# Three weight blocks loaded and split row by row beside x, and a halo fold moved ahead of the first query, in an eight-core two-layer trunk

**Profiler page.** How to read it: one execution, slowest core, us unless ns; L and a number is a source line. 1 busy time by engine, 2 the same in 40 slices (tenths; PEclk the granted TensorE clock), 3 DMA queues, 4 the chain that set the end, 5 groups by cost and what they waited for, 6 DMA issues and landing times.

```text
span 365.7 us, 6159 instructions; the slowest of 8 cores (362.5 to 365.7 us)
## 1 busy us (share of the span) xinstructions
PE 350.7 (96%) x2042; PEld 289.0 (79%) x2042; DVE 254.0 (69%) x484; ACT 201.1 (55%) x318; POOL 9.3 (3%) x17
## 2 busy tenths in 40 slices
PE   6699999999999999999999999999999989999993
PEld 6488798987888889888888888898787865587772
DVE  2489479796886685578649647867469647797653
ACT  3594656647726634472645257364375338666742
POOL 2100220000000000000000000000000010000000
PEclk9989999999999999999999999999999999999998
DMA  7996163211311320131113013113306999950001
GB/s 163 282 325 221 58 201 115 75 43 59 115 59 58 110 65 0 59 115 60 38 57 135 4 58 116 59 55 119 116 3 203 316 313 337 290 209 2 0 2 57
DMA packets 12014, 42.72 MB, mean 117 GB/s; under 512 B 1248, under 2 KB 1520, under 8 KB 11856
## 3 DMA queue, kind: packets, MB, share of 16 engines
q1 hardware_dynamic: 11232, 39.35, 33.4%
q0 software_dynamic: 752, 2.99, 2.5%
HBM read 41.81 MB, written 0.52 MB: 116 GB/s over the span
## 4 chain that ended last, share of the span: by engine, by line
PE 88%; DVE 3%; DMA 3%; issue 2%; ACT 1%; SPq 1%; DVEq 0%; ACTq 0%
PE ps L457 17%; PE ps L459 16%; PE ps L458 16%; PE ps L481 7%; PE ps L568 5%; PE ps L514 4%; PE ps L742 4%; PE ps L482 3%; DMA x_raw<-x_t 3%; PE ps L532 2%; PE ps L504 2%; PE ps L468 2%; PE ps L778 1%; PE ps L542 1%; PE ps L830 1%
## 5 line engine op out<-in xcount | busy, mean ns | idle before, releaser
L457 PE MATMUL ps<-h,w_hi 128*128 128x512 f32 x224 | 90.0, 402 | 0.0
L459 PE MATMUL ps<-h,w_lo 128*128 128x512 f32 x224 | 87.6, 391 | 0.0
L458 PE MATMUL ps<-h,w_hi 128*128 128x512 f32 x224 | 87.3, 390 | 0.0
L459 PEld LDWEIGHTS ps<-h,w_lo 128*128 128x128 f32 x224 | 42.1, 188 | 9.0
L457 PEld LDWEIGHTS ps<-h,w_hi 128*128 128x128 f32 x224 | 42.1, 188 | 8.5 <-issue 0.2
L458 PEld LDWEIGHTS ps<-h,w_hi 128*128 128x128 f32 x224 | 42.2, 188 | 8.2 <-issue 0.2
L1254 DVE TENSOR_TENSOR w_lo<-raw,w_hi 128x1024 fp32r<-128x1024 f32 x33 | 39.8, 1220 | 2.2 <-ACT w_hi L916 2.0
L481 PE MATMUL ps<-h,w_hi 128*128 128x384 f32 x128 | 38.7, 369 | 0.2 <-issue 0.2
L916 ACT CAST w_hi<-raw 128x1024 fp32r<-128x1024 f32 x34 | 35.1, 1039 | 1.5 <-PE ps L459 1.5
L482 PE MATMUL ps<-h,w_lo 128*128 128x192 f32 x128 | 32.1, 251 | 0.0
L1353 DVE TENSOR_TENSOR fs<-ps,rstd 128x1024 f32<-128x1024 f32 x8 | 9.8, 1224 | 23.9 <-PE ps L459 19.6
(11 more groups left out here) (263 smaller groups left out, 644.2 us busy)
## 6 DMA issues: line engine op xcount, KB each, us to landing
raw<-weights SPq DMA_DIRECT2D x38, 512.0 KB, 3.8
w_q<-weights SPq DMA_DIRECT2D x4, 1024.0 KB, 11.7
x_raw<-x_t SPq DMA_DIRECT2D x7, 512.0 KB, 11.4
raw<-weights SPq DMA_DIRECT2D x1, 2048.0 KB, 10.9
w_gate_late<-weights SPq DMA_DIRECT2D x1, 2048.0 KB, 23.2
w_out<-weights SPq DMA_DIRECT2D x1, 2048.0 KB, 29.7
w_q<-weights SPq DMA_DIRECT2D x1, 2048.0 KB, 15.4
raw<-weights SPq DMA_DIRECT2D x1, 1024.0 KB, 14.7
```

What stands on the lines that cost most here:

```text
L457: pe.matmul(dst, w[0], v[0], start=start, stop=False)
L458: pe.matmul(dst, w[0], v[1], start=False, stop=False)
L459: return pe.matmul(dst, w[1], v[0], start=False, stop=stop)
```

**Timings so far.**

| | before |
|---|---|
| median of 3 runs | 366.45 us |
| the profiled execution's own time | 367.27 us |
| its span on the slowest core (core 4) | 365.7 us |
| spans of the eight cores | 362.5 to 365.7 us |
| granted TensorE clock, mean of each core | 0.992 to 0.999 |
| TensorE matmul busy | 350.7 us (96%) |
| VectorE busy | 254.0 us (69%) |
| ScalarE busy | 201.1 us (55%) |
| chain that ended last | TensorE 88%, VectorE 3%, DMA 3% |

**Reference program.**

```python
def rmsnorm(x, gain):
    y = xf * lax.rsqrt(jnp.mean(xf * xf, axis=-1, keepdims=True) + RMS_EPS)
    return y * gain

def hgrn2_mixer(h, w_in, lower_bound, gn_gain, w_out):
    proj = h @ w_in                       # (1024, 1024) @ (1024, 4096)
    q_raw, f_raw, i_raw, gate = jnp.split(proj, 4, axis=-1)
    q, v = silu(q_raw), i_raw
    log_f = logaddexp(log(lb), log1p(-lb) + log_sigmoid(f_raw))
    k = (1.0 - lb) * sigmoid(-f_raw)
    b = cumsum(log_f) within chunks of 64
    ...
    o = rmsnorm_per_head(o_inter + o_intra) * gn_gain
    return (o * silu(gate)) @ w_out

for layer in range(2):
    h = rmsnorm(x, norm_pre[layer])
    y = hgrn2_mixer(h, ...) if layer == 0 else swa_sink_mixer(h, ...)
    x = x + rmsnorm(y, norm_post[layer])
```

**Patch.** Blocks 0, 1 and 2 are all loaded and split by groups of rows (rows 0, 1, 2-3, 4-5, 6-7), each group ahead of its rows of x; rows 0 and 1 of x come in two halves of tokens each. TensorE multiplies all three blocks as the rows arrive; in the last row it finishes one block after the other, and the mean stands in row 6. Six more warm-up matmuls. ScalarE, not VectorE, copies the halo out, and the fold stands ahead of the first query row. On VectorE one low part (i of head 1) goes ahead of the forget gate's take. The block's first-group semaphores are replaced by one count for each kind.

```diff
-EARLY_BLOCKS = 2
-EARLY_ROWS = 2
+EARLY_BLOCKS = 3
+ROW_GROUPS = ((0, 1), (1, 2), (2, 4), (4, 6), (6, KB))
+HALVED_ROWS = 2
...
-WARM_UP_FIRST = 13
+WARM_UP_FIRST = 19
...
-            load_x(0, S.first_tokens_loaded, TOKEN_HALVES[0])
-            sp.dma_start(raw[:, 0:EARLY_BLOCKS, FIRST], weights[0:EARLY_BLOCKS, :, FIRST].rearrange("n p c -> p n c"))\
-                .then_inc(S.first_loaded, 16)
-            load_x(0, x_loaded[0], TOKEN_HALVES[1])
-            load_x(1, x_loaded[1])
-            for n in range(EARLY_BLOCKS):
-                sp.dma_start(raw[:, n, REST], weights[n, :, REST]).then_inc(raw_loaded[n], 16)
-            for k in range(2, KB):
-                load_x(k, x_loaded[k])
+            for g, (first, end) in enumerate(ROW_GROUPS):
+                c = row_columns(g)
+                sp.dma_start(raw[:, 0:EARLY_BLOCKS, c], weights[0:EARLY_BLOCKS, :, c].rearrange("n p c -> p n c"))\
+                    .then_inc(rows_loaded[g], 16)
+                for k in range(first, end):
+                    if k < HALVED_ROWS:
+                        load_x(k, half_loaded[k], TOKEN_HALVES[0])
+                    load_x(k, x_loaded[k], TOKEN_HALVES[1] if k < HALVED_ROWS else slice(0, T))
...
-            for k in range(KB):
-                for v_part, w_part in ((0, 0), (1, 0), (0, 1)):
-...
-            pe.wait_ge(*low_ready(BLK["f", 1]))
-            project_all(BLK["f", 1], turn_ps, 0, range(4))
-...
-            project_all(BLK["f", 1], turn_ps, 0, range(4, KB))
-            project_all(BLK["f", 1], turn_ps, 1).then_inc(S.block_used, 1)
+            early = (proj[0], proj[1], turn_ps)
+
+            def early_pass(k, n, half, v_part, w_part):
+                c = TOKEN_HALVES[half]
+                pe.wait_ge(S.rows_lo if w_part else S.rows_hi, group_of(k) + 1)
+                pe.wait_ge(S.x_lo if v_part else S.x_hi, parts_of_x(k, half))
+                return pe.matmul(early[n][:, c], part(col_blocks(n), ALL, k)[w_part], h[:, v_part, k, c],
+                                 start=k == 0 and not v_part and not w_part, stop=k == KB - 1 and w_part == 1)
...
+            for k in range(KB - 1):
+                if k < HALVED_ROWS:
+                    order = [(half, *parts[i]) for half in range(2) for i in range(3)]
+                else:
+                    order = [(half, *parts[i]) for i in range(3) for half in range(2)]
+                for half, v_part, w_part in order:
+                    if k == KB - 2 and (half, w_part) == (0, 1):
+                        x_mean()
+                    for n in range(EARLY_BLOCKS):
+                        early_pass(k, n, half, v_part, w_part)
+            for n in range(EARLY_BLOCKS):
+                for v_part, w_part in parts:
+                    for half in range(2):
+                        last = early_pass(KB - 1, n, half, v_part, w_part)
+                last.then_inc(S.block_used, 1)
...
-            queries_by_token(0)
-            queries_by_token(1)
             pe.wait_ge(S.halo_taken, 2)
             pe.wait_ge(S.cols_set, 5)
             for k in range(KB):
                 last = pe.matmul(halo_ps[:, k * CHUNK:(k + 1) * CHUNK], halo_parts[:, k * P:(k + 1) * P], fold[:],
                                  start=True, stop=True)
             last.then_inc(S.halo_folded, 1)
+            queries_by_token(0)
+            queries_by_token(1)
...
+            def rows_high(g):
+                act.wait_ge(rows_loaded[g], 16)
+                c = row_columns(g)
+                a.copy(w_hi[:, 0:EARLY_BLOCKS, c], raw[:, 0:EARLY_BLOCKS, c]).then_inc(S.rows_hi, 1)
+
+            for k in range(KB):
+                if k == ROW_GROUPS[group_of(k)][0]:
+                    rows_high(group_of(k))
...
+            def take_halo(g):
+                act.wait_ge(S.block_used, BLK_OUT_A + 7 + g)
+                a.copy(halo_parts[:, g * HALF:(g + 1) * HALF], ps[:, 2 + g, :]).then_inc(S.halo_taken, 1)
...
+            def rows_low(g):
+                dve.wait_ge(S.rows_hi, g + 1)
+                c = row_columns(g)
+                v.tensor_tensor(w_lo[:, 0:EARLY_BLOCKS, c], raw[:, 0:EARLY_BLOCKS, c],
+                                w_hi[:, 0:EARLY_BLOCKS, c].bitcast(F32), ALU.subtract).then_inc(S.rows_lo, 1)
...
+            low(BLK["i", 1])
             take_gates(1)
-            low(BLK["i", 1])
```

More of the change, by code:

```diff
@@ L80, in low_on_vector @@
     return n >= BLK_OUT_A or A_ORDER[n] != ("g", 0)
-DVE_BLOCKS = [n for n in range(BLK_Q) if low_on_vector(n)]
-POOL_BLOCKS = [n for n in range(BLK_Q) if not low_on_vector(n)]
+DVE_BLOCKS = [n for n in range(EARLY_BLOCKS, BLK_Q) if low_on_vector(n)]
+POOL_BLOCKS = [n for n in range(EARLY_BLOCKS, BLK_Q) if not low_on_vector(n)]
 Z_B = 0
@@ L262, in build @@
         bound_exped bound_step
-        first_tokens_loaded first_loaded first_hi first_lo x_hi x_lo x_squared x_summed x_mean rms_logged rstd_ready
+        rows_hi rows_lo x_hi x_lo x_squared x_summed x_mean rms_logged rstd_ready
         w_hi_ready w_lo_dve w_lo_pool late_hi_ready late_lo_ready block_used
@@ L281, in build @@
     raw_names = [f"raw_loaded{i}" for i in range(RAW_SLOTS)] + [f"x_loaded{k}" for k in range(KB)] \
-        + [f"late_loaded{i}" for i in range(len(LATE_GROUPS))]
+        + [f"late_loaded{i}" for i in range(len(LATE_GROUPS))] \
+        + [f"rows_loaded{g}" for g in range(len(ROW_GROUPS))] + [f"half_loaded{k}" for k in range(HALVED_ROWS)]
     S = namedtuple("Semaphores", names)(*(nc.alloc_semaphore(n) for n in names))
     R = namedtuple("LoadSemaphores", raw_names)(*(nc.alloc_semaphore(n) for n in raw_names))
-    raw_loaded, x_loaded, late_loaded = R[:RAW_SLOTS], R[RAW_SLOTS:RAW_SLOTS + KB], R[RAW_SLOTS + KB:]
+    counts = (RAW_SLOTS, KB, len(LATE_GROUPS), len(ROW_GROUPS), HALVED_ROWS)
+    raw_loaded, x_loaded, late_loaded, rows_loaded, half_loaded = (
+        R[sum(counts[:i]):sum(counts[:i + 1])] for i in range(len(counts)))
     def split_slot(n):
@@ L338, in low_ready @@
     def low_ready(n):
+        if n < EARLY_BLOCKS:
+            return S.rows_lo, len(ROW_GROUPS)
         if low_on_vector(n):
@@ L358, in col_blocks, with row_columns, group_of, parts_of_x @@
         return hi.rearrange("p (k m) -> p k m", k=KB), lo.rearrange("p (k m) -> p k m", k=KB)
-    FIRST, REST = slice(0, EARLY_ROWS * P), slice(EARLY_ROWS * P, KB * P)
+    def row_columns(g):
+        first, end = ROW_GROUPS[g]
+        return slice(first * P, end * P)
+    def group_of(k):
+        return next(g for g, (first, end) in enumerate(ROW_GROUPS) if first <= k < end)
+    def parts_of_x(k, half):
+        return 2 * k + half + 1 if k < HALVED_ROWS else HALVED_ROWS + k + 1
+    def loads_of(n):
+        return n // RAW_SLOTS + (n % RAW_SLOTS >= EARLY_BLOCKS)
     TOKEN_HALVES = (slice(0, HALF), slice(HALF, T))
@@ L426, in _ @@
             pool.memset(scores[:], 0.0).then_inc(S.buffers_set, 1)
-            pool.wait_ge(S.x_hi, 4)
+            pool.wait_ge(S.x_hi, parts_of_x(2, 0))
             pool.dma_start(ident[:], identity).then_inc(S.consts_loaded, 16)
@@ L434, in low @@
             def low(n):
-                pool.wait_ge(S.w_hi_ready, n + 1)
+                pool.wait_ge(S.w_hi_ready, n - EARLY_BLOCKS + 1)
                 hi, lo = split_slot(n)
@@ L440, in _ @@
                 low(n)
-            pool.wait_ge(S.x_lo, KB + 1)
+            pool.wait_ge(S.x_lo, parts_of_x(KB - 1, 0))
             pool.wait_ge(S.x_squared, KB)
@@ new lines, in early_pass, with x_mean @@
+            def early_pass(k, n, half, v_part, w_part):
[4 more added lines that the diff above has]
+                                 start=k == 0 and not v_part and not w_part, stop=k == KB - 1 and w_part == 1)
+            def x_mean():
+                pe.wait_ge(S.x_summed, KB - 1)
+                for half in range(2):
+                    last = pe.matmul(ps[:, 6 + half, :], ones[:], acc[:, half * HALF:(half + 1) * HALF],
+                                     start=True, stop=True)
+                last.then_inc(S.x_mean, 1)
@@ new lines, in _ @@
+            parts = ((0, 0), (1, 0), (0, 1))
+            for k in range(KB - 1):
[8 more added lines that the diff above has]
+                        early_pass(k, n, half, v_part, w_part)
@@ L912, in high @@
             def high(n):
-                act.wait_ge(raw_loaded[n % RAW_SLOTS], 16 * (n // RAW_SLOTS + 1))
+                act.wait_ge(raw_loaded[n % RAW_SLOTS], 16 * loads_of(n))
                 if n >= SPLIT_SLOTS:
@@ L932, in square_x @@
                 a.activation(x_sq[k % len(x_sq)] if k else acc[:], x_raw[:, k], ACT.Square).then_inc(S.x_squared, 1)
[L934 to L940, removed]
-                act.wait_ge(x_loaded[k], 16)
[L942 to L946, removed]
+            def rows_high(g):
[5 more added lines that the diff above has]
+                    rows_high(group_of(k))
+                if k < HALVED_ROWS:
+                    act.wait_ge(half_loaded[k], 16)
+                    x_high(k, TOKEN_HALVES[0])
```

(26 more changed lines are left out.)

**Predicted.** TensorE was taken to bound the kernel from the first real matmul on, after starving for x. Sum: 366.4 - 5.1 (first stage) - 0.4 (halo fold) + 0.5 (lost later) = 361.4 us; predicted 361.5, 8 in 10 between 359.9 and 364.3.

**After the run.** New time over old: 0.9951, so close to no change.

With the change the kernel takes 364.85 us (median of 22 runs, 364.07 to 370.12) and without it 366.58 us (22 runs, 365.94 to 368.44). Runs in which one die ran at a visibly lower clock are left out of all comparisons that follow; of the rest the medians are 364.81 and 366.58 us and the ratio is 0.9951, interval [0.9940, 0.9961]. The kernel is 0.5% faster, some 1.7 us, where 5 us were forecast.

A forecast was written before the change was run, and what follows sets the result against it.

The forecast's parts named there:

- The end of the first stage: TensorE's first stage, three blocks per row of x: ends at 42.9 us, next stage before at 48.02 us; saves 5.1 us.
- Its start, 48.02 us: Reference point of the saving: when TensorE's next stage began before the change, read from the timeline.
- The rate of 0.227 us: First stage on TensorE: one matmul per 0.227 us at full rate, so 144 matmuls take 32.7 us.
- the 1 us allowed for waits on x: First stage on TensorE: 1 us added for waits in the first two rows of x.
- The first matmul: Start of TensorE's first stage, taken as 7.5 us in the sum that ends at 42.9 us.
- VectorE's chain: Decayed keys after the first stage: chain starts about 4 us earlier, so little gain is lost, perhaps 0.5 us.
- 0.5 was allowed: After the first stage: perhaps 0.5 us of the gain lost, added back in the sum.
- The halo fold: Changes places with queries and fills TensorE's 0.37 us wait for ScalarE; counted as 0.4 us gained.
- The longer warm-up: Before TensorE's first real matmul: fills a gap of 1.44 us and costs nothing.
- The feared way to a slower kernel: Loads of x: 512-byte pieces load slowly, rows come late, clock low longer; about 368 us; slower given 0.05.

**Why the kernel gained 1.7 us and not 5.**

**The main cause of the gain, shown.** TensorE no longer starves while x arrives. From its first real matmul to the second stage the median core took 38.1 us before and 36.3 us after, in the profiled executions; the longest went from 40.4 to 36.3 us. Before, TensorE waited 0.9 to 3.3 us in all for x behind its first matmul, on every core; after, on none. The third block's work does most of it: with waits issued once per group of three matmuls, taking that block out of the early rows made this stage 36.8 instead of 34.7 us and brought back gaps of 0.7 to 1.4 us on five cores. In the whole kernel's time that was 365.22 against 363.92 us, with ratios whose intervals overlap. Where the other 1.3 us of the stage came from, which the kernel with two early blocks had too (38.1 to 36.8 us), is not shown: the finer loads, the waits once per group and six more warm-ups were in it together, and the warm-ups account for at most 0.4 us.

Half clock is the smaller part. Two cores that stayed at full clock through this stage before the change (3 and 7) still took 38.4 and 39.2 us, with 2.4 and 3.3 us of waits for x; and with 13 warm-ups in the changed kernel six of eight cores had 3.4 us at half clock, and the stage took 36.4 us against 36.3. The clock fell behind waits for x: it was 0.66 over 17 to 22 us behind a wait of 1.5 us before the change (core 4), and behind one of 1.4 us with the third block taken out (core 1). The Trainium skill (TensorE: Matmul & The Clock Gate, section "HAM oscillation — how this bites in real kernels") tells of a kernel in which the wait for each load leaves the next short burst of matmuls at the low clock. The traces agree on some cores only: cores 3 and 7 before the change had waits of 1.2 and 1.4 us at the same place and kept the full clock.

**The main cause of the shortfall, shown on a usual core.** The new loop puts two semaphore waits (instructions that hold the queue until a counter has reached its value) ahead of every matmul, 144 times each and 51 ns apiece on TensorE's queue; before, it had 48 such waits for 96 matmuls. The distance between matmuls became 0.235 us instead of 0.227. With the waits once for each three matmuls it was 0.227 again, and the first stage shrank from 36.3 to 34.7 us. The change therefore saved about 3.4 us of a usual core's first stage and gave 1.6 back.

**The second cause, shown on the slowest core.** The time is that of the slowest core, and removing those waits alone brought it only to 363.92 us, 0.9 us less (0.4 by the ratios). On a core whose row of x lands late, VectorE's sum of squares ends late and TensorE waits for it before the matmuls of the mean of squares: 2.0 us on two cores. With three of the seven sums left out as well no core was late, though x was, and the kernel took 362.56 us, 2.3 us less than the change and clear of the noise. The forecast was 361.5.

**The terms of the forecast.**
- The end of the first stage was forecast to move from 48.02 to 42.9 us, 5.1 us. This term failed, in four ways.
  - Its start, 48.02 us, was that of the slowest core of one profiled execution, the one with both gaps and half clock. The median core began its second stage at 46.52 us: 1.5 us of the 5.1 were not there to be had on most cores. The slowest core does set the time, but this execution took 367.27 us, 0.8 more than the median from which the sum was subtracted. The two profiled executions lie 3.2 us apart (367.27 and 364.07), the medians 1.7: in 0.7 us the first was slower than usual, in 0.8 us the second faster.
  - The rate of 0.227 us was read from the old loop, and the diff's two waits inside the innermost loop were put at nothing. With the 1 us allowed for waits on x, the stage was to take 35.4 us; it took 36.3. With waits once per group it took 34.7, so the allowance was more than enough and the loop's waits were more than the whole excess.
  - The first matmul came at 8.22 us on the median core, not 7.5: 0.7 us. The piece of weights now stands ahead of x's first half in the queue, and that half was ready at 8.02 us instead of 6.67; before, TensorE had waited for the weights.
  - All cores were taken to be alike. That a late row of x reaches TensorE through the sum of squares was not in the sum.
- VectorE's chain was to start about 4 us earlier. It did not. The mean's matmuls began at 37.24 us on the median core, 36.60 before, since they now stand behind 6.7 rows of three blocks, and VectorE's first taking of f began at 42.05 us on the median core against 41.02. What followed took 253.7 us instead of 253.5, 0.25 us lost where 0.5 was allowed: a wrong reason, and luck that the effect was small; the chain had slack. Without the loop's waits this bites more: 254.1 us.
- The halo fold was to bring 0.4 us by filling a wait of 0.37 us for ScalarE. The wait is gone and it brought 0.4 to 0.5: the rest of the span fell from 64.2 to 63.8 us, and was 64.3 us with that part alone undone. Right.
- The longer warm-up was to cost nothing and was given no gain. The cost was right here: it held up the first matmul on one core of eight, by 0.3 us. That it holds the clock was missed: with 13 instead of 19, six of eight cores fell to half clock between 8 and 14 us, though that cost the stage only 0.1 us.
- The feared way to a slower kernel, small pieces that hold up x until each row comes late, did not come about: in the profiled execution no row of the early stage had a gap after the change. In small it did: the first x was 1.35 us later.

The mean of the cores adds up exactly where medians do not: 2.1 us (first stage) - 0.3 (later first matmul) - 0.3 (to x1) + 0.4 (rest) = 1.9 us, from 364.0 to 362.1 us in the two profiled executions. That the kernel's time moved by nearly the same 1.7 us is in part chance, as it follows the slowest core of each run.

**What to carry to other kernels.**

Cost the instructions that a loop adds, not only the arithmetic: here matmuls were 0.227 us apart, and two waits of 51 ns ahead of each already set the pace; issue a wait once, where its condition first matters. Fill a starved load phase with more work for each arriving row, and then look at what other result that phase feeds (here the sum of squares), as it becomes the next limit. Do not take the reference point of a saving from the slowest core of one profile: compare that execution's time with the median of the runs, look at all cores, and ask separately what makes a core the slowest.

**What the runs showed of the hardware that was not expected.**

- A semaphore wait is a 51 ns item on TensorE's queue. With waits issued once for three matmuls they left the distance at 0.227 us; with two per matmul, one ahead of the weight load and one ahead of the matmul, it was mostly 0.23 to 0.24 us, and now and then 0.27 to 0.31.
- The loss to these waits is gone for a time after the array was slow or busy otherwise. In the last row, behind the mean, core 3 of the changed kernel ran at 0.227 us in spite of the waits. With 13 warm-ups, the six cores that had 3.4 us at half clock showed a median distance of 0.227 us in the stage, the two without it 0.234 to 0.235. Half clock cost that kernel almost nothing (36.4 against 36.3 us), and this fits. A queue that gets ahead meanwhile would explain it; no run tests that.
- The cores of one execution get x at different times: with two early blocks the first stage took 35.2 us on one core and 38.7 on another. With three it took 36.2 to 36.3 on all eight in the fastest execution, and 35.9 to 37.1 in the one with only the halo part undone.
